# Rotary swap by VectorE's shuffle, logits with tokens on partitions, and a moved cast

**Trace summary.** How to read it: one execution, slowest core, us unless ns; L and a number is a source line. 1 busy time by engine, 2 the same in 40 slices (tenths; PEclk the granted TensorE clock), 3 DMA queues, 4 the chain that set the end, 5 groups by cost and what they waited for, 6 DMA issues and landing times.

```text
span 4462.7 us, 77177 instructions; the slowest of 8 cores (4414.1 to 4462.7 us)
## 1 busy us (share of the span) xinstructions
PE 3112.4 (70%) x22739; PEld 1705.0 (38%) x23019; DVE 2014.2 (45%) x4983; ACT 1647.5 (37%) x2633; POOL 1284.6 (29%) x1036
## 2 busy tenths in 40 slices
PE   3568855668763566776456777546368888999998
PEld 0225533334442343443224444324234444444443
DVE  0125645435543444545343554443335555555555
ACT  0225655334443444443434444433122333323322
POOL 1221314112212412221331222121234444444443
PEclk7779978789986788888677899758689999988887
DMA  9433653255549334545623222348668677766730
GB/s 159 147 98 56 86 106 125 79 106 121 107 84 77 113 93 106 112 107 87 94 96 104 76 69 68 42 126 226 108 199 307 227 264 241 238 215 210 228 106 1
DMA packets 233672, 581.75 MB, mean 130 GB/s; under 512 B 108240, under 2 KB 125392, under 8 KB 208576
## 3 DMA queue, kind: packets, MB, share of 16 engines
q0 software_dynamic: 93984, 302.88, 26.9%
q1 hardware_dynamic: 139296, 273.91, 23.4%
HBM read 971.16 MB, written 202.31 MB: 263 GB/s over the span
## 4 chain that ended last, share of the span: by engine, by line
PE 46%; DMA 16%; issue 11%; DVE 10%; ACT 7%; POOL 6%; SPq 1%; another core or an unknown queue 1%; DVEq 1%; ACTq 0%; POOLq 0%
PE ps L1384 8%; PE ps L682 7%; DMA B_wd<-wsc_d,B_widx 6%; PE ps L1361 5%; PE ps L1356 5%; PE ps L757 5%; DMA A_ot<-od 4%; ACT A_pT L848 3%; PE ps L714 3%; POOL A_h2f L1183 3%; PE ps L698 2%; PE ps L773 2%; DMA Ada_adst<-w_ada 2%; PE ps L673 2%; PE ps L655 2%
## 5 line engine op out<-in xcount | busy, mean ns | idle before, releaser
L848 ACT ACTIVATE A_pT<-ps 128x1024 bf16<-128x1024 f32 (+3 forms) x768 | 695.1, 914 | 508.4 <-PE ps L698 391.0
L682 PE MATMUL ps<-A_hT,A_wub 128*128 128x512 bf16 x1557 | 422.6, 415 | 166.0 <-DVE A_rt L1055 81.2
L714 PE MATMUL ps<-A_dv,A_pT 128*128 128x129 bf16 x4352 | 390.6, 233 | 103.7 <-DVE A_pT L1066 58.1
L1384 PE MATMUL ps<-B_wd,B_aT 128*128 128x512 bf16 x1390 | 366.4, 424 | 84.1 <-DMA B_wd<-wsc_d,B_widx 83.3
L714 PEld LDWEIGHTS ps<-A_dv,A_pT 128*128 128x128 bf16 x4352 | 301.0, 104 | 181.6 <-issue 127.8
L1361 PE MATMUL ps<-B_wgu,B_xT 128*128 128x512 bf16 x1390 | 358.1, 404 | 0.1
L1422 ACT ACTIVATE B_sg<-ps 128x512 bf16<-128x512 f32 x174 | 103.9, 597 | 660.1 <-PE ps L1356 660.0
L1356 PE MATMUL ps<-B_wgu,B_xT 128*128 128x512 bf16 x1307 | 338.7, 405 | 7.5 <-ACT B_xT L1415 1.7
L1183 POOL TENSOR_TENSOR A_h2f<-A_h2f,A_B 128x1024 f32<-128x1024 f32 x64 | 152.2, 2379 | 656.7 <-DVE A_h2f L1126 656.7
L1055 DVE TENSOR_TENSOR A_rt<-ps,A_cosb 128x512 f32<-128x512 f32 x208 | 143.8, 691 | 400.6 <-ACT A_qraw L831 395.4
L1160 POOL TENSOR_TENSOR A_hb<-A_h2f,A_B 128x1024 bf16<-128x1024 f32 x64 | 154.5, 2414 | 555.4 <-DVE A_h2f L1040 555.4
(11 more groups left out here) (187 smaller groups left out, 4923.7 us busy)
## 6 DMA issues: line engine op xcount, KB each, us to landing
A_xs<-x SPq DMA_DIRECT2D x128, 512.0 KB, 5.6
wsc_gu<-w_exp POOLq DMA_DIRECT2D x32, 1024.0 KB
x2d<-A_xs SPq DMA_DIRECT2D x64, 512.0 KB, 3.9
x2d<-mod_scr SPq DMA_DIRECT2D x64, 512.0 KB
Ada_adst<-w_ada SPq DMA_DIRECT2D x12, 2048.0 KB, 11.2
A_wub<-wsc_in SPq DMA_DIRECT2D x32, 512.0 KB, 6.8
wsc_d<-w_exp POOLq DMA_DIRECT2D x16, 1024.0 KB
A_xs<-w_out SPq DMA_DIRECT2D x32, 512.0 KB, 4.4
```

What stands on the lines that cost most here:

```text
L682: i_ = e.matmul(pb, lhsT=w[:, kk, col * 128:(col + 1) * 128], rhs=hT[:, kk, j * 512:(j + 1) * 512], start=(kk == 0), stop=(kk == 7))
L714: i_ = e.matmul(bank(ob)[:, m * 129:(m + 1) * 129], lhsT=pt[:, o0:o0 + 128], rhs=dv[:, x["c0"] + ci, h, :], start=(x["c0"] == 0 and ci == ...
L848: e.activation(out=dst, in_=src, func=AF.Exp, scale=0.125).then_inc(SEM["act_pr"], 1)
L1384: i_ = e.matmul(bank(4 + half), lhsT=aT[p % 2][:, 4 * x + m, :], rhs=wd[x][:, m * 1024 + half * 512:m * 1024 + half * 512 + 512], start=(x ...
```

**Timings so far.**

| what | value |
|---|---|
| time, median of 3 runs | 4504.03 us (4487.85 to 4597.94) |
| the profiled execution: its time, span of the slowest core | 4464.2 us, 4462.7 us |
| TensorE matmuls busy | 3112.4 us, 70% |
| VectorE / ScalarE / GpSimd busy | 2014.2 us, 45% / 1647.5 us, 37% / 1284.6 us, 29% |
| stretch 420 to 3300 us (attention): TensorE, VectorE, ScalarE, GpSimd busy | 1809, 1301, 1201, 700 us of 2880 us |
| stretch 3550 to 4462 us (experts): TensorE busy | 849.57 us of 912 us |
| chain that ended last, by engine | PE 46%, DMA 16%, issue 11%, DVE 10%, ACT 7%, POOL 6% |

**Computes.**

```python
def apply_rope(x, cos, sin):            # rotate-half, HEAD_DIM = 64
    x1, x2 = jnp.split(x, 2, axis=-1)
    return x * cs + jnp.concatenate([-x2, x1], axis=-1) * sn

h = rmsnorm(x, g_mix[l]) * (1.0 + sc1) + sh1
proj = h @ w_in[l]                      # (B, S, 2304): dq, dk, dv, sq, sk, sv
# dq, dk: 4 heads x 2 halves x 64, rotated; causal differential attention
# sq (8 heads), sk (2 heads) x 64, rotated; sliding window of 128, with sinks
mix = jnp.concatenate([o_diff, o_swa], axis=-1) @ w_out[l]
x = x + gt1 * mix
h2 = rmsnorm(x, g_ffn[l]) * (1.0 + sc2) + sh2
grp_logits = h2 @ w_rg + b_rg           # 4 groups
exp_logits = h2 @ w_re + b_re           # 16 experts: 20 logits per token
# top-1 group, top-2 experts in it, SwiGLU experts, gate, final rmsnorm
```

**Modification.** Three parts, all in the mixing stage.

Rotary. The columns of q and k in the input projection are reordered on the host so that rotary partners lie 16 partitions apart inside a block of 32, and the sine table carries the sign. ScalarE's bf16 copy and TensorE's multiplication by the swap matrix are gone. VectorE multiplies by the cosine and then shuffles the projection out of the same PSUM bank; GpSimd multiplies the shuffled tile by the sine and adds.

Logits. The activations become the stationary operand and the router weights the moving one, so the logits come out with tokens on partitions; the copy and the transpose after them are gone.

Cast and squares. ScalarE's cast of the normed row to bf16, and its store, move from the step d2 to a new step d2c at the end of the same round. The two norms write their squares into the f32 tile h2f, no longer into the bf16 tile hb, and the waits on the two tiles are swapped accordingly.

```diff
 # the rounds (s56_steps)
-            for i in range(NT + 6):
-                add("lgt", i - 6)
+            for i in range(NT + 5):
                 add("logit", i - 5)
                 add("d2", i - 3)
                 add("bt", i - 1)
                 add("otld", i)
...
                 add("d1", i - 2)
+                add("d2c", i - 3)
 # banks: pb takes none any more
             elif k == "pa":
-                FREE[bk] = [("dve_rt1", r + 1)]
+                FREE[bk] = [("dve_rt2", r + 1)]
 # TensorE
-                elif k == "pb":
-                    waits(e, x["free"])
-                    e.wait_ge(SEM["dve_consts"], 4)
-                    e.wait_ge(SEM["act_qr"], x["r"] + 1)
-                    e.matmul(bank(x["bank"]), lhsT=rt_b[:], rhs=qraw_s[x["r"] % 2][:], start=True, stop=True).then_inc(SEM["bg_full"], 1)
...
                     for kk in range(8):
-                        i_ = e.matmul(bank(x["bank"])[0:20, 0:128], lhsT=wr_f[:, kk, :], rhs=h2Tf[:, kk, :], start=(kk == 0), stop=(kk == 7))
+                        i_ = e.matmul(bank(x["bank"])[:, 0:20], lhsT=h2Tf[:, kk, :], rhs=wr_f[:, kk, :], start=(kk == 0), stop=(kk == 7))
-                elif k == "lgt":
-                    waits(e, x["free"])
-                    e.wait_ge(SEM["dve_lgT"], x["gt"] + 1)
-                    e.transpose(out=bank(x["bank"])[:, 0:20], in_=lgT[0:20, :], identity=ident_f[0:20, 0:20]).then_inc(SEM["bg_full"], 1)
 # ScalarE
-                    e.activation(out=hb[x["hs"]][:], in_=xs[x["n"] % 3][:], func=AF.Square, scale=1.0 / 32, accum_out=ap).then_inc(SEM["act_self"], 1)
+                    e.activation(out=h2f[x["hs"]][:], in_=xs[x["n"] % 3][:], func=AF.Square, scale=1.0 / 32, accum_out=ap).then_inc(SEM["act_self"], 1)
...
-                elif k == "pa":
-                    e.wait_ge(SEM["bg_full"], x["full"])
-                    waits(e, x["qw"])
-                    e.copy(out=qraw_s[x["r"] % 2][:], in_=bank(x["bank"])).then_inc(SEM["act_qr"], 1)
...
-                elif k == "d2":
+                elif k == "d2c":
+                    waits(e, x["hbw"])
                     e.wait_ge(SEM["pool_h2"], x["gt"] + 1)
                     e.copy(out=hb[x["hs"]][:], in_=h2f[x["hs"]][:]).then_inc(SEM["act_h2c"], 1)
 # VectorE
                 elif k == "pa":
                     r, j = x["r"], x["j"]
-                    e.wait_ge(SEM["act_qr"], r + 1)
+                    e.wait_ge(SEM["bg_full"], x["full"])
                     e.wait_ge(SEM["l_rope"], 32)
                     if r >= 2:
                         e.wait_ge(SEM["pool_rope"], r - 1)
                     e.tensor_tensor(out=rt1_s[r % 2][:], in0=bank(x["bank"]), in1=cosb[:, j * 512:(j + 1) * 512], op=ALU.mult).then_inc(SEM["dve_rt1"], 1)
-                elif k == "pb":
-                    r, j = x["r"], x["j"]
-                    e.wait_ge(SEM["bg_full"], x["full"])
-                    if r >= 1:
-                        e.wait_ge(SEM["pool_rope"], r)
-                    e.tensor_tensor(out=rt2[:], in0=bank(x["bank"]), in1=sinb[:, j * 512:(j + 1) * 512], op=ALU.mult).then_inc(SEM["dve_rt2"], 1)
+                    e.stream_shuffle(out=qsh[r % 2][:], in_=bank(x["bank"]), mask=[(i + 16) % 32 for i in range(32)]).then_inc(SEM["dve_rt2"], 1)
 # GpSimd
                 elif k == "pb":
                     r, cs = x["r"], slice(x["j"] * 512, (x["j"] + 1) * 512)
                     e.wait_ge(SEM["dve_rt2"], r + 1)
+                    e.wait_ge(SEM["l_rope"], 32)
+                    e.tensor_tensor(out=qsh[r % 2][:], in0=qsh[r % 2][:], in1=sinb[:, cs], op=ALU.mult).then_inc(SEM["pool_sin"], 1)
                     waits(e, x["dw"])
-                    e.tensor_tensor(out=DST[x["dst"]][:, cs], in0=rt1_s[r % 2][:], in1=rt2[:], op=ALU.add).then_inc(SEM["pool_rope"], 1)
+                    e.wait_ge(SEM["pool_sin"], r + 1)
+                    e.tensor_tensor(out=DST[x["dst"]][:, cs], in0=rt1_s[r % 2][:], in1=qsh[r % 2][:], op=ALU.add).then_inc(SEM["pool_rope"], 1)
 # host
+ROT = np.array([(i // 32) * 16 + i % 16 + 32 * ((i % 32) // 16) for i in range(64)])
+    w_in_ext[:, 640:] = w_in_ext[:, 640:].reshape(1024, -1, 64)[:, :, ROT].reshape(1024, -1)
```

More of the change, by code:

```diff
@@ L92, in build_nc @@
     c_ident = din("c_ident", [128, 128])
-    c_rt = din("c_rt", [128, 128])
     c_tri = din("c_tri", [128, 128])
@@ L115, in build_nc @@
         ident_b = rP.alloc("ident_b", [128, 128], BF16)
-        rt_b = rP.alloc("rt_b", [128, 128], BF16)
         tri_b = rP.alloc("tri_b", [128, 128], BF16)
@@ L168, in build_nc @@
         wub = [rA.alloc(f"wub{i}", [128, 8, 256], BF16) for i in range(2)]
-        qraw_s = [rA.alloc(f"qraw{i}", [128, 512], BF16) for i in range(2)]
+        qsh = [rA.alloc(f"qsh{i}", [128, 512], F32) for i in range(2)]
         rt1_s = [rA.alloc(f"rt1_{i}", [128, 512], F32) for i in range(2)]
-        rt2 = rA.alloc("rt2", [128, 512], F32)
         ev = [rA.alloc(f"ev{i}", [128, 2, 128], F32) for i in range(3)]
@@ L181, in build_nc @@
         h2Tf = rA.alloc("h2Tf", [128, 8, 128], F32)
-        lgT = rA.alloc("lgT", [128, 128], F32)
         bst = [rA.alloc(f"bst{i}", [128, 512], F32) for i in range(2)]
@@ L232, in build_nc @@
         signal("bg_full", "sc_full", "av_done",
-               "act_self", "act_silu", "act_rs1", "act_hT", "act_v", "act_qr", "act_pr", "act_oT", "act_rs2",
+               "act_self", "act_silu", "act_rs1", "act_hT", "act_v", "act_pr", "act_oT", "act_rs2",
                "act_h2c", "act_h2T", "act_route", "act_ev", "act_consts",
                "dve_self", "dve_consts", "dve_ada", "dve_A1", "dve_A2", "dve_nrm", "dve_v", "dve_rt1", "dve_rt2",
-               "dve_mask", "dve_of", "dve_ss", "dve_osb", "dve_osw", "dve_res", "dve_d2", "dve_h2T", "dve_lgT", "dve_lg",
+               "dve_mask", "dve_of", "dve_ss", "dve_osb", "dve_osw", "dve_res", "dve_d2", "dve_h2T", "dve_lg",
                "dve_route", "dve_route1", "dve_route2", "dve_msum", "dve_idx", "dve_wab", "st_wab", "st_gate",
-               "pool_ms", "pool_hb", "pool_rope", "pool_wob", "pool_h2", "mix_done")
-        signal("l_cact", "l_ident", "l_wsci", "l_c1", "l_c2", "l_c3", "l_dlam", "l_late", "l_tok", "l_rope", "l_A1", "l_B1", "l_A2", "l_B2",
+               "pool_ms", "pool_hb", "pool_rope", "pool_sin", "pool_wob", "pool_h2", "mix_done")
+        signal("l_cact", "l_ident", "l_wsci", "l_c1", "l_c2", "l_dlam", "l_late", "l_tok", "l_rope", "l_A1", "l_B1", "l_A2", "l_B2",
                "l_ot", "st_tab0", "st_tab", "l_wcast")
@@ L481, in build_nc @@
                 sl = x["hs"] = HN[gi] = next_h()
-                x["hbw"] = HB[sl]
-                HB[sl] = []
+                x["hw"] = HF[sl]
             elif k == "norm2":
@@ L487, in build_nc @@
                 sl = x["hs"] = HN[gi]
-                x["hw"] = HF[sl]
+                x["hbw"] = HB[sl]
                 RX[n] = [("dve_nrm", gi + 1)]
@@ L510, in build_nc @@
                 bk = use_bank(x, pos)
-                FREE[bk] = [("dve_rt1", r + 1)]
+                FREE[bk] = [("dve_rt2", r + 1)]
                 WEND[x["wn"]] = x["full"]
-                x["qw"] = [("bg_full", RB[r - 2])] if r >= 2 else []
             elif k == "pb":
                 r = x["r"] = T.add("pb") - 1
-                bk = use_bank(x, pos)
-                FREE[bk] = [("dve_rt2", r + 1)]
-                RB[r] = x["full"]
                 x["dw"] = [("sc_full", SLAST[x["dst"]])] if x["dst"] in SLAST else []
@@ L600, in build_nc @@
                 x["n"] = XN[(x["seq"], x["t"], "otld")]
+                x["hs"] = HN[("d", x["gt"])]
+            elif k == "d2c":
                 sl = x["hs"] = HN[("d", x["gt"])]
-                x["hw"] = HF[sl]
+                x["hbw"] = HB[sl]
                 HB[sl] = [(f"st_h2{sl}", T.add(f"h2{sl}", 16))]
@@ L611, in build_nc @@
                 bk = use_bank(x, pos)
-                FREE[bk] = [("dve_lgT", x["gt"] + 1)]
+                FREE[bk] = [("dve_lg", x["gt"] + 1)]
                 CV[("f", x["gt"])] = x["full"]
-                x["ow"] = [("bg_full", CV[("g", x["gt"] - 1)])] if x["gt"] else []
-            elif k == "lgt":
-                bk = use_bank(x, pos)
-                FREE[bk] = [("dve_lg", x["gt"] + 1)]
-                CV[("g", x["gt"])] = x["full"]
             elif k == "route" and x["part"] == 7:
@@ L771, in mix_pe @@
                     e.wait_ge(SEM["act_h2T"], x["gt"] + 1)
+                    e.wait_ge(SEM["l_late"], 16 * 6)
                     for kk in range(8):
-                        i_ = e.matmul(bank(x["bank"])[0:20, 0:128], lhsT=wr_f[:, kk, :], rhs=h2Tf[:, kk, :], start=(kk == 0), stop=(kk == 7))
+                        i_ = e.matmul(bank(x["bank"])[:, 0:20], lhsT=h2Tf[:, kk, :], rhs=wr_f[:, kk, :], start=(kk == 0), stop=(kk == 7))
                     i_.then_inc(SEM["bg_full"], 1)
-                elif k == "lgt":
-                    waits(e, x["free"])
-                    e.wait_ge(SEM["dve_lgT"], x["gt"] + 1)
```

(30 more changed lines are left out.)

**Predicted.** The prediction took waits between engines, with no engine full and TensorE in program order, to bound the mixing stages. Gains of 137 + 76 + 5 = 218 us took 4504 to about 4290 us, range 4170 to 4410.

**Outcome.** The edit saved 8.7% of the run time.

The changed kernel takes 4140.92 us in the median (4106.91 to 4256.42, 4 runs), beside 4512.07 us for the kernel before (4487.85 to 4597.94, 4 runs). The ratio is 0.9135, 95% interval 0.9048 to 0.9223: 8.65% faster.

A forecast was written before the change was run, and what follows sets the result against it.

The forecast's parts named there:

- Half back as waits for the exponentials: Rotary: of 273 us on TensorE, half was expected back as waits for the exponentials, leaving 137 us gained.
- 273 us of matmuls and waits on TensorE: Rotary, 208 rounds: 84 us of swap matmuls, 130 us idle before them, 59 us of the projections' waits for a bank.
- the next term: Rotary: half of the projections' 118 us of waits for VectorE's two multiplies counted as saved, 59 us.
- The bank: Rotary: one bank per round instead of two, so the next projection more often finds one free; 59 us of 118 us.
- The shuffle: Rotary on VectorE: a shuffle of the same 128x512 tile out of PSUM replaces the second multiply at the same 0.69 us.
- GpSimd's second pass: Rotary: one more GpSimd multiply per round at 1.27 us, some 265 us in all, on an engine busy 29%.
- slower outcome that I named: Shuffle about 3 us, or GpSimd's second pass lengthening rounds while scores wait: about 4620 us; slower by over 2%: 0.04.
- The cast: Row cast at the round's end finds its data ready; a quarter of ScalarE's 303 us wait counted, 76 us gained.
- The logits: Logits: a transpose and small copy per tile go, weight loads of 128 columns replace those of 20; 5 us gained.

**Why the prediction missed low.**

The forecast was 4290 us with a range of 4170 to 4410 us, and the kernel took 4140.92 us: the direction was right, and the gain, 371 us between the medians, was 1.7 times the 218 us forecast. In the profiled executions, cut into stages at the exponentials, with the median over the eight cores of each stage and the sum of these (the stage sum below), the gain was 356 us, and 278 us of it lay in heads 0 to 2 of sequences 1 to 3, where rotary rounds run beside the output projection and norm of the sequence before.

**The main cause.** The old rotary sent every projection from TensorE to ScalarE and back: a copy on ScalarE, then a swap matmul that waited for the copy, with the matmuls of attention in order behind it. Removing that chain gave most of the gain. The rotary part alone, put into the kernel before, took 229 us off the stage sum (4426.9 to 4197.6 us), about 250 us by the ratio of core spans. When the copy and a matmul of the same size were put back into the changed kernel in that chain, 207 us came back, 5.6% of the time of the kernel before by the ratio; the copy alone cost 21 us (0.9%), the matmul alone, waiting for no copy, 50 us (2.1%). So about half (by ratios) to two thirds (by stage sums) of the cost needed both pieces, the matmul standing for the copy, and the rest was the pieces' own.

**"Half back as waits for the exponentials": the step that failed.** I counted 273 us of matmuls and waits on TensorE for the rotary part and took half of it off, since I expected TensorE to wait for exponentials instead. The term was put at 137 us and measured 229 to 250 us. The discount was argued from no row. The scores' waits, first in the kernel before, then with the rotary part alone, then in the changed kernel, each on the slowest core:

```profile
L698 PE MATMUL ps<-A_qT,A_kT 64*128 64x128 bf16 x4352 | 251.7, 232 | 89.0 <-ACT A_pT L848 46.4 <-issue 13.7 <-POOL A_kT L1165 11.2
...
L689 PE MATMUL ps<-A_qT,A_kT 64*128 64x128 bf16 x4352 | 249.5, 230 | 128.1 <-ACT A_pT L835 77.3 <-POOL A_kT L1150 43.2 <-issue 5.2
...
L681 PE MATMUL ps<-A_qT,A_kT 64*128 64x128 bf16 x4352 | 251.0, 232 | 123.4 <-POOL A_kT L1136 53.5 <-ACT A_pT L825 35.4 <-issue 32.7
```

With the rotary part alone the waits for an exponential rose by 31 us on these cores (by 18 us between the medians of the eight cores), not by the 137 us that were taken off, and with the cast moved as well they fell below those of before. But 273 us is not what must be paid in full either: when only a matmul was put back, waiting for a bank and for no copy, TensorE had 122 us more of matmuls and waits before them, and the time rose by 50 us, or 90 us by the ratio. The lucky part is that the 273 us itself was near: the trace's slowest core lacks records of 34 of the 208 swap matmuls, and the six cores that have all of them show 144 to 154 us of idle time before them where 130 us was counted, while the next term was too large.

**The bank.** I expected the projections to find a bank free more often. Their waits for VectorE's rotary instructions went from 118 us (81.2 + 36.7) to 94.1 us. I counted 59 us and 24 us came.

**The shuffle.** Taken at the 0.69 us of the multiply that it replaced, it measured 0.727 us. The Trainium skill, "VectorE: DVE Perf Modes", section "The perf-mode tier table (the rule you actually need)", lists the stream shuffle in mode 1x for bf16, fp32 and PSUM operands, and likewise a tensor_tensor that reads PSUM; this trace agrees, as the f32 shuffle out of PSUM takes within 41 ns of a multiply of the same shape.

**GpSimd's second pass.** Taken at 1.27 us, it measured 1.197 us, 249 us in all, on an engine that is now busy 38%. It was not free: the rows above show the scores waiting for GpSimd's k for 11.2 us before and 53.5 us after, 18 us of it ahead of the very first score, which had waited 2.6 us. That is a small form of the slower outcome that I named, in which the next scores wait for a longer rotary round. It did not outweigh what else changed: with the shuffle, GpSimd's sine and the new logits kept and the old chain put back, the stage sum was 4278.1 us, beside 4287.7 us for the kernel before with only the cast moved. That slower outcome's figure, about 4620 us, was also mis-added: 208 rounds of 2 us less the 218 us of gains would have been about 4700 us.

**The cast.** The mechanism was right: ScalarE's idle before the casts fell from 302.7 to 3.8 us. The size was not. I took a quarter of the wait, 76 us; moving the cast alone took 139 us off the stage sum, nearly half of the wait (about 190 us by the ratio), and putting it back into the changed kernel added 118 us by that measure and about 80 us by the ratio. Again I had allowed for more to be hidden behind projections than was.

**The logits.** Taken at 5 us; the changed kernel with the cast put back, which is the rotary part with the new logits and squares, was 9 us below the rotary part alone by stage sums and 32 us below by core medians, which leaves it open. On TensorE little was to be had: weight loads grew as the matmuls shrank, and the logit matmuls are busy 127.0 us after and 134.9 us before.

The range was too narrow for the same reason as the centre was too high: both discounts, half of the rotary's 273 us and three quarters of the cast's 303 us, were guesses in one direction, and the range allowed for a gain of 334 us at most.

**What to carry to other kernels.**

Look for a result that leaves TensorE, is handled by another in-order engine and comes back to TensorE in the same step: all later matmuls stand behind it. Here that chain cost 207 us by stage sums where its two pieces alone cost 71 us (5.6% and 3.0% by ratios). Don't discount such a term by half without a row; a matmul that waits only for a bank is cheaper (50 to 90 us for 122 us on TensorE). Idle time on the other engine is no measure: ScalarE stood 364 us for projections at a price of 21 to 40 us as long as TensorE didn't wait for ScalarE, while 303 us of standing before the casts, with scores ready behind, cost 139 to 190 us. Work that is free in a stretch with slack (rotary in sequence 0, 15 us) must be costed anew in the stretch without.

**What the runs showed of the hardware.**

ScalarE kept to its order although a later instruction was ready: in the kernel with the chain put back the copy of a projection done at 1245.7 us started at 1246.24, behind a norm's three instructions. The Trainium skill, "TensorE: Matmul & The Clock Gate", section "Architectural detail: the array is 16× 32×32, not 1× 128×128", says that ScalarE's and VectorE's queues are strict first-in, first-out; the trace agrees. TensorE stood 0.94 us for that copy in this round, and 0.54 us of the delay was the norm's.

The granted clock differed by stretch. In heads 0 to 2 of sequence 1, TensorE was busy 72% of the stretch before and 81% after (312.0 of 433.4 us, 282.8 of 348.7 us), and the clock was 0.87 before and 0.90 after. The projections' matmuls took 406 to 409 ns on average before on cores 4 to 7 (415 ns on core 2, the slowest) and 397 to 400 ns after on the same four; 1664 of them at some 9 ns make about 15 us of the gain (an estimate) that no count of instructions shows. In head 3 of the same sequence, with TensorE busy 53% and 59%, the clock was 0.73 and 0.71, so there the busier stretch did not have the higher clock.

The same kernel differs between chips: the kernel before had a core median of 4451.6 us on one and 4395.1 us on the other, 1.3% apart. That is more than what the copy alone cost, and why the ratios are taken on the same chip.
